# Pre-norm tiles placed in the DeltaNet's list of steps, with the weights loaded in column groups

## The edit

The 17 norm tiles become a stream "N" of the DeltaNet's list, tiles 0 and 1 ahead of window 0 and the others from time -63 on at a pitch of 9.1 in the units of the list; constants (the diagonal convolution weights gdgw, the decay rate, the HGRN2 bounds) become a stream "C". A window waits for the tiles that it reads instead of for the last one. The row buffers lie where the DeltaNet's output ogdnT will be, so the first output waits for the last tile's transposes; there are two xs buffers instead of three, and the squares are written into xs. The weights are laid out in column groups of 512 (q, k, v, z) and loaded group by group, the 8 gate columns first and z later, in the first window; the casts of the FFN weights start one window later. Many step times and lags are new.

```diff
 GTIMES = {
     "period": 66.0,
-    "L": (0.7, 4.9, 9.1, 11.9, 16.1, 19.0, 19.9, 26.0, 30.2, 33.0, 37.2, 40.0, 42.8, 48.4, 51.3, 55.5, 56.9, 59.7, 62.5),
-    "R": (68.1, 73.7, 80.7, 88.8, 98.7, 116.9, 122.6, 123.2),
-    "G": (-62.5, -55.5, -42.6),
+    "L": (0.8, 5.4, 9.2, 12.0, 16.2, 19.1, 20.0, 26.1, 30.3, 33.1, 37.3, 40.8, 42.9, 48.5, 51.4, 55.6, 57.0, 58.2, 62.6),
+    "R": (68.1, 73.7, 80.7, 88.8, 97.7, 115.9, 121.6, 123.2),
+    "G": (-62.9, -55.9, -43.0),
     "A": (-68.4, -61.4, -57.1, -52.9, -47.3, -43.1, -38.9, -36.1, -33.3, -30.5, -24.8, -20.6, -20.0),
-    "P": (-7.7, -4.9, -3.7, -2.3),
-    "B": (-97.4, -81.8),
+    "P": (-12.0, -10.1, -8.0, 0.1),
+    "B": (-97.7, -82.1),
+    "N": (-1.6, 0.0, 3.1, 6.5, 8.5),
+    "N_at": -114.9,
+    "N_pitch": 6.7,
+    "N2_at": -63.0,
+    "N2_pitch": 9.1,
+    "C": (-114.0, -110.5, -76.1, -32.8),
...
-            self.xs = [A.new("xs%d" % i, [128, D], BF16) for i in range(3)]
-            self.junk = [A.new("junk%d" % i, [128, D], BF16) for i in range(3)]
+            self.xs = [A.new("xs%d" % i, [128, D], BF16) for i in range(2)]
...
-            if ti >= 3:
-                e.wait_ge(n_act, N.tag, "sq", ti - 3)
-            e.act(N.junk[ti % 3][0:rows, :], xt[0:rows, :], AF.Square, accum_out=st(0)).then_inc(*n_act.up(N.tag, "sq", ti))
+            if ti >= 2:
+                e.wait_ge(n_pe, N.tag, "tr", ti - 2)
+            e.act(N.xs[ti % 2][0:rows, :], N.xb[ti % 3][0:rows, :], AF.Square, accum_out=st(0)).then_inc(*n_act.up(N.tag, "sq", ti))
...
-    def pe_norm(e, N):
-        for ti in range(N.ntiles):
+        return chain
+
+    def pe_norm(e, N, bank):
+        def chain(ti):
             rows = rows_of(ti)
+            yield
+            yield
+            yield
+            ps = PSB[bank(n_dve, N.tag, "dst", ti)]
             e.wait_ge(k_dve, "ones")
-            e.wait_ge(*turn(e, ti % 3, n_dve, N.tag, "dst", ti))
             e.wait_ge(n_dve, N.tag, "xs", ti)
             for k in range(8):
-                t = e.tr(PSB[ti % 3][:, k * 128:k * 128 + rows], N.xs[ti % 3][0:rows, k * 128:(k + 1) * 128], ident_bf[0:rows, 0:rows])
+                t = e.tr(ps[:, k * 128:k * 128 + rows], N.xs[ti % 2][0:rows, k * 128:(k + 1) * 128], ident_bf[0:rows, 0:rows])
             t.then_inc(*n_pe.up(N.tag, "tr", ti))
...
+    def dve_norm(e, N, bank_of):
+        def chain(ti):
             rows = rows_of(ti)
+            yield
+            yield
             e.wait_ge(n_act, N.tag, "rstd", ti)
-            if ti >= 3:
-                e.wait_ge(n_pe, N.tag, "tr", ti - 3)
-            e.ts(N.xs[ti % 3][0:rows, :], N.xb[ti % 3][0:rows, :], N.stat[0:rows, 64 + ti:65 + ti], None, ALU.mult).then_inc(*n_dve.up(N.tag, "xs", ti))
-
-        scale(0)
-        for ti in range(N.ntiles):
-            rows = rows_of(ti)
-            if ti + 1 < N.ntiles:
-                scale(ti + 1)
-            src = PSB[ti % 3][:, 0:1024].rearrange("p (k t) -> p k t", k=8)[:, :, 0:rows]
+            e.ts(N.xs[ti % 2][0:rows, :], N.xb[ti % 3][0:rows, :], N.stat[0:rows, 64 + ti:65 + ti], None, ALU.mult).then_inc(*n_dve.up(N.tag, "xs", ti))
+            yield
+            yield
             e.wait_ge(k_dve, "vec")
             e.wait_ge(n_pe, N.tag, "tr", ti)
-            e.tt(N.dst[:, :, 128 * ti:128 * ti + rows], src, bc_free(vc(N.gname, 0, 8), rows), ALU.mult).then_inc(*n_dve.up(N.tag, "dst", ti))
-
-
-
-
+            ps = PSB[bank_of[N.tag, "dst", ti]]
+            e.tt(N.dst[:, :, 128 * ti:128 * ti + rows], ps[:, 0:1024].rearrange("p (k t) -> p k t", k=8)[:, :, 0:rows], bc_free(vc(N.gname, 0, 8), rows), ALU.mult).then_inc(*n_dve.up(N.tag, "dst", ti))
+            yield
+
+        return chain
...
-    wqkv = A.new("wqkv", [128, 8, 1536], BF16)
+    wqkv = A.new("wqkv", [128, 3, 8, 512], BF16)
     off_wz = A.off
-    wz = A.new("wz", [128, 8, 520], BF16)
+    wz = A.new("wz", [128, 8, 512], BF16)
+    wba = A.new("wba", [128, 8, 8], BF16)
     assert A.off <= Z0
     A.off = Z0
-    NX = Norm("x", x_rows, 17, "g_pre_mix", xnT, Z0)
+    NX = Norm("x", x_rows, 17, "g_pre_mix", xnT, OFF_OHG)
+    assert A.off <= OFF_OGDN
     A.off = Z0
...
+        for ti in range(NX.ntiles):
+            for s, t in enumerate(GTIMES["N"]):
+                at = GTIMES["N_at"] + GTIMES["N_pitch"] * ti if ti < 2 else GTIMES["N2_at"] + GTIMES["N2_pitch"] * (ti - 2)
+                steps.append((at + t, len(steps), ("N", ti, s)))
+        for s, t in enumerate(GTIMES["C"]):
+            steps.append((t, len(steps), ("C", 0, s)))
...
-            e.wait_ge(n_dve, "x", "dst", 16)
+            e.wait_ge(n_dve, "x", "dst", min(2 * j + 1, 16))
             ps = bank(g_act, "aexp", j)
-            e.wait_ge(g_wz, 7)
+            e.wait_ge(g_ba, "ba")
             for k in range(8):
-                e.mm(ps[0:4, 0:W], wz[:, k, 516:520], xnT[:, k, tok0:tok0 + W], start=(k == 0), stop=(k == 7))
+                e.mm(ps[0:4, 0:W], wba[:, k, 4:8], xnT[:, k, tok0:tok0 + W], start=(k == 0), stop=(k == 7))
             for k in range(8):
-                m = e.mm(ps[0:4, 256:256 + W], wz[:, k, 512:516], xnT[:, k, tok0:tok0 + W], start=(k == 0), stop=(k == 7))
+                m = e.mm(ps[0:4, 256:256 + W], wba[:, k, 0:4], xnT[:, k, tok0:tok0 + W], start=(k == 0), stop=(k == 7))
             m.then_inc(*g_pe.up("ba", j))
...
+                    e.wait_ge(wa_ld[p // 2], "gdn", 3)
+                    c0 = 256 * (p % 2) + 128 * cc
                     for k in range(8):
-                        e.wait_ge(wa_ld[k], "gdn")
-                        m = e.mm(ps[:, cc * 256:cc * 256 + W], wqkv[:, k, (2 * p + cc) * 128:(2 * p + cc + 1) * 128], xnT[:, k, tok0:tok0 + W], start=(k == 0), stop=(k == 7))
+                        m = e.mm(ps[:, cc * 256:cc * 256 + W], wqkv[:, p // 2, k, c0:c0 + 128], xnT[:, k, tok0:tok0 + W], start=(k == 0), stop=(k == 7))
...
+                if j == 0:
+                    e.wait_ge(n_pe, "x", "tr", 16)
                 e.tt(ogdnT[:, :, t0:t0 + TT], gln2[:, c, :, 0:TT], zsg[:, :, c * TT:(c + 1) * TT], ALU.mult).then_inc(*g_dve.up("og", j, c))
...
-        e.wait_ge(n_dve, "x", "dst", 16)
-        e.copy(wcv[:, :, :].rearrange("p j k -> p (j k)"), vc("w_conv", 0, 48)).then_inc(*g_dve.up("wcv"))
-        e.wait_ge(g_dve, "wcv")
-        e.tt(dgw[:, :, :], AP(ident_bf, 0, [[128, 128], [0, 48], [1, 128]]), AP(wcv, 0, [[48, 128], [1, 48], [0, 128]]), ALU.mult).then_inc(*g_dve.up("dgw"))
-        e.ts(gghalf[:, :], vc("g_gdn", 0, 1), 0.25, None, ALU.mult)
-        e.memset(gS32[:, :, :], 0.0)
-        e.memset(gSbf[:, :, :], 0.0).then_inc(*g_dve.up("S00"))
-        e.wait_ge(g_act, "nA")
-        e.ts(gnA[:, :], gnA[:, :], -1.0, None, ALU.mult).then_inc(*g_dve.up("nA"))
-        gdn_all(e, "dve", {"L": st_l, "R": st_r, "G": st_g, "A": st_a, "P": st_p, "B": st_b})
+        def st_c(_):
+            e.wait_ge(k_dve, "vec")
+            e.tt(vc("tmp4", 0, 4), vc("l1", 0, 4), vc("l0", 0, 4), ALU.subtract).then_inc(*k_dve.up("t4"))
+            yield
+            e.wait_ge(g_act, "nA")
+            e.ts(gnA[:, :], gnA[:, :], -1.0, None, ALU.mult).then_inc(*g_dve.up("nA"))
+            e.ts(gghalf[:, :], vc("g_gdn", 0, 1), 0.25, None, ALU.mult)
+            e.memset(gS32[:, :, :], 0.0)
+            e.memset(gSbf[:, :, :], 0.0).then_inc(*g_dve.up("S00"))
+            yield
+            e.copy(wcv[:, :, :].rearrange("p j k -> p (j k)"), vc("w_conv", 0, 48)).then_inc(*g_dve.up("wcv"))
+            e.wait_ge(g_dve, "wcv")
+            e.tt(dgw[:, :, :], AP(ident_bf, 0, [[128, 128], [0, 48], [1, 128]]), AP(wcv, 0, [[48, 128], [1, 48], [0, 128]]), ALU.mult).then_inc(*g_dve.up("dgw"))
+            yield
+            dve_bounds(e)
+            yield
+
+        gdn_all(e, "dve", {"L": st_l, "R": st_r, "G": st_g, "A": st_a, "P": st_p, "B": st_b, "N": dve_norm(e, NX, gbk), "C": st_c})
 
 
     def pool_gdn(e):
-        for k in range(8):
-            e.dma(wqkv[:, k, :], w_gd[:, k, 0:1536]).then_inc(*wa_ld[k].up("gdn"))
-            e.dma(wz[:, k, :], w_gd[:, k, 1536:2056]).then_inc(*g_wz.up(k))
+        e.dma(wba[:, :, :], w_ba).then_inc(*g_ba.up("ba"))
+        for g in range(3):
+            for i in range(4):
+                e.dma(wqkv[:, g, 2 * i:2 * i + 2, :], w_gd[:, g, 2 * i:2 * i + 2, :]).then_inc(*wa_ld[g].up("gdn", i))
         pool_masks(e)
-        e.dma(crow[:, :, :, :], st_conv_in).then_inc(*g_crow.up("crow"))
-
         def st_g(j):
             (tok0, W, TT, cs, is_s) = GW[j]
             negm = C("negB_s", 64) if is_s else C("negG_p")
@@ -1408,7 +1445,11 @@
             for c in cs:
                 e.wait_ge(g_dve, "D1a", j, c)
                 e.tt(D1[c][0:TT, :, 0:TT], D1[c][0:TT, :, 0:TT], negb, ALU.add).then_inc(*g_pool.up("D1", j, c))
-            for k in range(3 * j, min(3 * j + 3, 22)):
+            if j == 0:
+                for i in range(4):
+                    e.dma(wz[:, 2 * i:2 * i + 2, :], w_gd[:, 3, 2 * i:2 * i + 2, :]).then_inc(*g_wz.up(i))
```

(75 more changed lines are left out.)

## What the kernel has to compute

```python
xn = rmsnorm(x, g_pre_mix)                       # (T, 1024)
(..., gdn_qkv, gdn_z, gdn_a, gdn_b, ...) = _split_in(xn @ w_in)
qkv, conv_new = causal_conv(gdn_qkv, conv_buf, w_conv)   # width 4
gq, gk, gv = split(silu(qkv)); gq, gk = l2norm(gq) * 128**-0.5, l2norm(gk)
beta = sigmoid(gdn_b)
glog = -exp(a_log) * softplus(gdn_a + dt_bias)
o_gdn, s_gdn_new = gdn_chunked(gq, gk, gv, beta, glog, s_gdn)   # 4 heads, 128x128 state
o_gdn = rmsnorm(o_gdn, g_gdn_out) * silu(gdn_z)
```

## Baseline

| what | value |
|---|---|
| profiled execution | 1742.66 us, span of the core shown 1741.1 us |
| TensorE, VectorE, ScalarE, GpSimd busy | 86%, 49%, 43%, 25% |
| chain that ended last | TensorE 71%, ScalarE 10%, VectorE 9%, DMA 6% |
| 20 to 60 us: TensorE busy, DMA engines | 10.1 of 40 us, 0.83 to 1.05 |
| 60 to 70 us: TensorE busy, DMA engines | 4.17 of 10 us, 0.40 |
| 110 to 200 us: TensorE, VectorE, ScalarE busy | 76.7, 58.4 and 54.2 of 90 us |
| 200 to 530 us: TensorE, VectorE, ScalarE busy | 270.1, 228.8 and 228.6 of 330 us |
| granted clock of 80-90, 90-100, 110-120 us | 0.66, 1.00, 0.51 |
| ScalarE per norm tile beside the square: accumulator read, two small steps | 0.186 us, 2 x 0.203 us |
| DeltaNet outputs (ogdnT) of the prompt, first and last start | 213.3 us and 537.3 us, 16 of them |

### Profiler output for the unedited kernel

How to read it: one execution, slowest core, us unless ns; L and a number is a source line. 1 busy time by engine, 2 the same in 40 slices (tenths; PEclk the granted TensorE clock), 3 DMA queues, 4 the chain that set the end, 5 groups by cost and what they waited for, 6 DMA issues and landing times.

```text
span 1741.1 us, 28230 instructions; the slowest of 8 cores (1730.9 to 1741.1 us)
## 1 busy us (share of the span) xinstructions
PE 1489.9 (86%) x11575; PEld 949.1 (55%) x11686; DVE 855.2 (49%) x1371; ACT 755.1 (43%) x1460; POOL 440.4 (25%) x495
## 2 busy tenths in 40 slices
PE   1488889888874887888779999999999999999996
PEld 1366778777663576667654444444444444444543
DVE  3756667777663377875562222226732331422431
ACT  3456766776764446566663222226511211212211
POOL 3031122121113242321112333336522211112112
PEclk9988898888886898999879999999999999999998
DMA  9444444223109653443256212104563341432411
GB/s 210 118 56 56 56 56 56 32 36 44 20 10 180 130 158 86 133 87 62 38 89 128 44 25 39 17 7 145 139 230 121 122 156 62 154 125 87 138 67 43
DMA packets 43281, 154.91 MB, mean 89 GB/s; under 512 B 5900, under 2 KB 8144, under 8 KB 42064
## 3 DMA queue, kind: packets, MB, share of 16 engines
q0 software_dynamic: 29696, 106.28, 30.2%
q1 hardware_dynamic: 13456, 46.82, 8.1%
HBM read 187.17 MB, written 36.33 MB: 128 GB/s over the span
## 4 chain that ended last, share of the span: by engine, by line
PE 71%; ACT 10%; DVE 9%; DMA 6%; issue 2%; POOL 1%; POOLq 0%; DVEq 0%; ACTq 0%; SPq 0%
PE psum L106 69%; ACT glnv L116 3%; PE psum L111 2%; DMA xt<-x_prompt 2%; DMA wfi<-w_ffn_in_h 2%; DMA wkv<-w_mem_kv 1%; ACT L116 1%; ACT mP L116 1%; DVE hS L121 1%; DVE hth L158 1%; ACT gTn L116 1%; ACT gPT L116 1%; DMA new_gdn_p<-gS 1%; DVE gqnT L133 1%; ACT hln L116 1%
## 5 line engine op out<-in xcount | busy, mean ns | idle before, releaser
L106 PE MATMUL psum<-hnT,wfi 128*128 128x512 bf16 (+1 forms) x1727 | 315.2, 342 | 7.1 <-DMA wfi<-w_ffn_in_h 5.4
L106 PEld LDWEIGHTS psum<-hnT,wfi 128*128 128x128 bf16 x1760 | 147.9, 98 | 172.7 <-DMA wfi<-w_ffn_in_h 6.8
L106 PE MATMUL psum<-xnT,wgate 128*128 128x512 bf16 (+1 forms) x937 | 188.7, 342 | 1.2
L116 ACT ACTIVATE fth<-psum 128x512 f32<-128x512 f32 x110 | 57.5, 523 | 238.9 <-PE psum L106 235.5
L116 ACT ACTIVATE mgth<-psum 128x512 f32<-128x512 f32 (+1 forms) x120 | 62.0, 523 | 196.2 <-DVE mgterm L133 116.2
L133 DVE SCALAR_TENSOR_TENSOR fs<-fth,psum 128x512 f32<-128x512 f32 x110 | 65.4, 594 | 147.3 <-ACT fth L116 146.5
L106 PEld LDWEIGHTS psum<-xnT,wgate 128*128 128x128 bf16 x960 | 82.9, 98 | 92.2 <-issue 1.6
L106 PE MATMUL psum<-wfoa,actT 128*128 128x512 bf16 (+1 forms) x566 | 129.7, 379 | 0.6
L101 POOL DMA_DIRECT2D wfi<-w_ffn_in_h x88 | 47.1, 535 | 237.4 <-PE psum L106 233.0
L106 PE MATMUL psum<-xnT,wqkv 128*128 128x256 bf16 (+1 forms) x864 | 102.1, 275 | 2.3 <-DVE gvbt L121 1.8
L133 DVE SCALAR_TENSOR_TENSOR mgterm<-mgth,psum 128x512 f32<-128x512 f32 (+1 forms) x80 | 47.5, 593 | 110.5 <-PE psum L106 94.1
(11 more groups left out here) (330 smaller groups left out, 2953.7 us busy)
## 6 DMA issues: line engine op xcount, KB each, us to landing
wfi<-w_ffn_in_h POOLq DMA_DIRECT2D x88, 512.0 KB, 3.9
w_ffn_in_h<-w_ffn_in POOLq DMA_DIRECT2D x22, 512.0 KB, 15.1
xt<-x_prompt SPq DMA_DIRECT2D x16, 512.0 KB, 9.0
oxt<-x_prompt SPq DMA_DIRECT2D x16, 512.0 KB, 3.7
y_prompt<-fyt SPq DMA_DIRECT2D x16, 512.0 KB, 2.6
wgate<-w_in_gates POOLq DMA_DIRECT2D x8, 768.0 KB, 7.0
w_ffn_out_h<-w_ffn_out POOLq DMA_DIRECT2D x22, 256.0 KB, 17.4
wfoa<-w_ffn_out_h POOLq DMA_DIRECT2D x17, 256.0 KB, 4.0
```

Source lines behind the costliest of these rows:

```text
L106: return self.go(self.h.matmul(out, lhsT=lhsT, rhs=rhs, start=start, stop=stop))
L116: return self.go(self.h.activation(out=out, in_=in_, func=func, **kw))
```

## Timing with the edit

Change in run time: -0.41%.

The kernel takes 1735.39 us (median of 7 runs, 1733.36 to 1739.8); the kernel before took 1743.3 us in the same comparison. The ratio is 0.9959, 95% interval 0.9947 to 0.9971: about 8 us faster, where 30 us were forecast. Some executions of any kernel here run in a slower state, in which one die shows a lower granted clock; the ratios count the others alone, and where the profiled execution had it, events are read from the cores of the other die.

What follows compares the result with a forecast made beforehand. The prediction took DMA and the row-buffer ring to bound the kernel ahead of the DeltaNet. A start 58 us earlier minus 28 us given back made 30 us: 1741.8 - 30 = 1712 us, range 1698 to 1730 us.

Steps and rivals of the forecast that it cites:

- What bounds the kernel before the DeltaNet: Ahead of the DeltaNet, DMA and one row-buffer ring: some 9 us wait per three tiles, projections only at 83.16 us.
- The start is 58 us earlier: Window 0: column groups at 24 to 38 us, projections end near 48 us, not 106.3, about 58 us earlier.
- the 6.56 us gdgw product: Ahead of window 0's projections: the product, 6.56 us on the old chain, would be made while weights are awaited.
- 28 us are given back: DeltaNet's first windows: fifteen norm tiles, 15, 29 and 25 us on TensorE, VectorE and ScalarE, partly hidden, charged 28 us.
- A tile costs ScalarE 1.65 us: Norm tiles among the first windows: each costs ScalarE about 1.65 us, 25 us for fifteen.
- Windows 1 to 7 keep their pitch of about 46 us: DeltaNet windows behind the first: they follow at their old pitch of about 46 us.
- Nothing behind the DeltaNet changes but its start: Stages after the DeltaNet: only their start moves, within the forecast total gain of 30 us.
- The strongest other way: Row loads: in-order engines stand five times for 9.2 us, 46 us, ending at 1758 us; slower was given 0.04.

Runs made afterwards that it cites:

- the first experiments: Four runs: changed kernel with later FFN casts, old step times, or both, and kernel before with new step times; ratios 0.9947, 0.9951, 0.9953, 1.0007.

## Looking back

### Why the gain was 8 us and not 30: the norm work costs more than was charged

The main cause, with its number: the norm work of tiles 2 to 16, put among the first windows, costs 45 us and not the 28 us that the prediction charged. With that work alone left out (constants sent into its place by DMA) the kernel takes 1690.1 us instead of 1735.4, and the first DeltaNet output comes at 158.4 us instead of 203.6: 45.3 and 45.2 us (49 us by the ratios of both to the kernel before timed beside them, 0.968 and 0.9959). The kernel before had its first output at 213.1 us. So the change is worth 54.7 us by the earlier start and pays 45.2 us back, and 9.5 us are left at that point.

The 45 us hold all that came with the tiles. On the chain from 22 us to the first output (means of 8 cores) the changed kernel has 23.5 us more of norm steps, 6.6 us more of table loads and 22.2 us of waiting for rows than the one without norm work, and 7.1 us less of the rest. With the row wait removed, by casts that start one window later, 37.0 of the 39.9 us that stay are norm steps and table loads. So about half of the 78 us of engine time that the norm work adds stood on the chain and was not hidden. The lower granted clock (0.83 with the norm work, 0.87 without, from 22 us to the first output on core 4) is in the 45 us too, and no run separates it.

Point by point:

- **What bounds the kernel before the DeltaNet** (DMA and the ring of row buffers; first dense projections at 83 us): right. Row waits of 12.1, 9.2, 9.2 and 6.0 us stood on its chain, one per three tiles.
- **The start is 58 us earlier** (column groups landed at 24 and 38 us, projections done at 48 us): right in size, but only without norm work. The groups landed at 21 and 36 us on core 4, and with the norm work left out the normed k of window 0 come at 59.2 us instead of 114.4, 55.2 us earlier. In the changed kernel they come at 81.2 us, since norm tiles stand inside window 0 too: 22 us of the 45 are lost there, and the prediction let window 0's projections run undisturbed. The last of them ends at 57.9 us in the changed kernel and at 43.9 us without norm work. The 106.3 us that the 48 us were compared with is the end of a block of 176 matmuls that holds gate products and convolutions too; before, the last projection itself ended at 99.2 us. One detail was wrong: the 6.56 us gdgw product is not made while weights are awaited. It stands on the chain at 30.1 us, behind the gates, with 2.65 us of memset, and the first column group had landed at 21 us.
- **28 us are given back**: this step failed, as a term of the sum that was mis-sized; it measured 45. The price was taken as about the work of the busiest single engine (29 us on VectorE), with idle shares of 35% and 40% read as room. Between the first projection and the first output the engines gained 18.6, 28.6 and 31.2 us of busy time (78 us together) and the stretch 46 us, 0.59 of the sum. So the work itself was sized about right on VectorE (28.6 against 29 us) and low on TensorE (15) and ScalarE (25), and what was wrong most is how much of it hides. VectorE's busy share was 64% without the norm work and 63% with it: the chain goes from engine to engine, a norm tile is such a chain too (ScalarE, VectorE, TensorE, VectorE), and its steps were added to the first chain and not laid beside it. TensorE waited 30.7 us in front of the norm's transposes.
- **A tile costs ScalarE 1.65 us**: its function tables were forgotten. Up to the first output ScalarE loads tables 17 times instead of 9, at 1283 ns. With the norm's Ln and Exp replaced by squares there were 8 loads, the first output came 5.5 us earlier and the mean of the cores fell by 8 us, from 1726.3 to 1718.4 us (the ratio to the kernel before from 0.9959 to 0.989). The Trainium skill, "ScalarE: Activation LUTs", section "What ACT_TABLE_LOAD costs", gives 1283 ns for the load and about as much again for a drain. This trace agrees on the load and not on the drain: a load starts 18 ns behind the instruction before it and the next instruction 11 ns behind the load (medians of 480 loads in the kernel after), so a switch took 1.31 us.
- **Windows 1 to 7 keep their pitch of about 46 us**: wrong in two ways. The 46 us were an average with short last windows; windows 1 to 5 ran at 52.5 us before. And they run at 54.2 us after, 7 us lost over four windows. The new step times and lags bring it: in the kernel before, with only these taken over, the four windows took 216.8 us instead of 210.0, and with the old ones put back in the changed kernel 209.9 us. Which of the many new times does it was not tested; with the casts one window later the four windows took 213.8 us at the same times. Little of it reaches the end, because the next stage waits for its weights and not for the last output: the kernel before with the new times had its last output 6.6 us later, its last HGRN weights 0.3 us later, and it took 1.0007 of its old time (0.9997 to 1.0016).
- **Nothing behind the DeltaNet changes but its start**: nearly. The last HGRN weights land 10.0 us earlier, the end comes 6.7 us earlier in the profiled execution. Over the 7 timed runs the mean of the cores is 1726.3 us, against 1736.8 us over the 15 runs of the kernel before that stood beside the first experiments. But the slowest core, which is the metric, stood 6.2 us above the mean before and 8.4 us after, so about 2 us of the 10.5 are not seen. What spreads the cores was not tested.
- **The strongest other way** (rows come late, five waits of 9.2 us, 46 us in all): there was one long wait and not five, and little of it was paid. The slowest core waited 19.95 us for rows at 101.6 us, the others 19.8 to 24.5 us, because the FFN weight casts of window 1 fill the DMA engines. With the casts one window later the longest time from issue to landing fell from 24.7 to 10.9 us, but the first output came only 5.3 us earlier and the time, 1734.55 us, is not told apart from 1735.39. Norm steps, table loads and DeltaNet steps came onto the chain in place of the wait.

What stays open: whether a better place for the norm tiles would hide more. Placed behind window 0's projections, they gave the k tiles 13 us earlier and the first output 8.6 us later, but that kernel's gate steps had been moved too, and it loaded tables 23 times instead of 17 up to the first output and 21 times instead of 11 from 200 to 510 us. The column groups, the two xs buffers and the first output's wait for the last tile's transposes were not tested alone; those transposes ended at 164 us, 40 us ahead of the first output, on core 4.

### What to carry to other kernels

Idle shares of engines that take turns in one chain of dependent steps need not be room. Work moved into such a stretch is better priced by the sum over all engines that it visits than by the busiest one. Here 0.59 of that sum was paid, a single case and no rule. Count it from the first step that it stands among, and count the function tables that it makes ScalarE switch. A long DMA wait on the chain is worth what remains when the work behind it has been done, so take it away before you put a price on it; and look for what the next stage really waits for (here its weights) before charging a slower pitch to the end.

### What the runs showed of the hardware

- VectorE's ogdnT write (two inputs in SBUF) takes 691 ns, and on core 4 1657 to 1667 ns when it starts right behind the start of GpSimd's gNT add (1148 ns, two inputs in SBUF); with the new step times it happened once in each of windows 0 to 5 on every core, in the kernel after and in the kernel before with those times. The two overlap by 1.11 us, and the write is 0.97 us longer than alone. In window 6 the add had begun 0.55 us before the write and ended 0.11 us after its start, and the write took 692 ns. The Trainium skill, "SBUF — State Buffer", section "SBUF: two separate sides", tells of an exclusive lock on a port pair shared by the two engines, which a VectorE operation with two SBUF inputs needs when the GpSimd operation reads SBUF; the trace agrees, with 691 against 1665 ns.
- A start that is earlier meets a lower clock earlier. Before, TensorE was granted 2.4 GHz at first, through its transposes of the norm and its first dense work, and fell to 1.2 GHz at 79 to 83 us on the eight cores; on core 4 that was at 82.9 us, after 5.8 us of gate and q projections and 5.0 us of idling, while VectorE made gdgw and cleared the state. After, it fell at 30 to 34 us; on core 4 at 30.4 us, after 5.9 us of the same projections and 1.7 us of idling. Over the first 100 us, one minus the granted clock, times time, adds up to 5 us before and 18 us after (mean of 8 cores); for a part of that time TensorE had nothing to do. With the norm left out the stretch from 22 us to the first output had 0.87 and with it 0.83.
